# Convolution woven between projection units, norm chunks spread over up pairs, and the first two token tiles' GLU units by turns

### What does this kernel compute?

```python
for l in range(2):
    h = rmsnorm(x, mix_norm_g[l])                      # x (8, 4096, 1024) float32
    u = h @ w_in[l] + b_in[l]                          # 1024 -> 2560
    a_val, a_gate, g_b, g_c, v_sc = split(u, 5)        # 512 channels each
    a = causal_dwconv(a_val * sigmoid(a_gate), conv_a_w[l]) + conv_a_b[l]   # 31 taps
    a = silu(layernorm(a, ln_a_g[l], ln_a_b[l]))
    s = g_b * causal_dwconv(g_c * v_sc, conv_b_w[l])   # 3 taps
    x = x + concat([a, s]) @ w_out[l]                  # 1024 -> 1024
    h = rmsnorm(x, ffn_norm_g[l])
    gate, val = split(causal_dwconv(h @ w_up[l], conv_f_w[l]), 2)           # 3 taps, 2 x 2816
    x = x + (silu(gate) * val) @ w_down[l]
return rmsnorm(x, final_norm_g)
```

### Which lines change?

- The convolution is cut into four parts, one per 128 channels, which run behind units 4 to 7 of the last tile's projection, in PSUM banks 6 and 7; its weight buffers (four in place of three) lie over resident weights already used, and GpSimd clears them. The transposes back and the squares of the first LayerNorm follow at units 7 and 8.
- A layer's first output projection takes each LayerNorm chunk into six groups as it comes; its first two up pairs, and the first two units of layer 1's last projection, take each chunk of h into four groups side by side.
- n1's chunks are applied one per up pair (2 to 9) instead of two (2 to 5), and the woven projection units move to later pairs.
- In the first pass, units 0 to 3 of tiles 0 and 1 run by turns, then units 4 to 9 of tile 0 and of tile 1. Tile 1's norm is put between its first unit and tile 0's.

```diff
-NWB = 3
+NWB = 4
...
-A_AFTER = [6, 7, 8, 10, 11, 12, 14, 15, 16, 18]
+A_AFTER = [9, 10, 11, 12, 13, 15, 16, 17, 18, 19]
 STREAM = _stream()
 UNIT = {name: q for q, name in enumerate(STREAM)}
+FIRST_TWO = [(t, u) for u in range(4) for t in range(2)] + [(t, u) for t in range(2) for u in range(4, 10)]
+ORDER_A = FIRST_TWO + [(t, u) for t in range(2, 2 * NT) for u in range(10)]
+POS = {name: n for n, name in enumerate(ORDER_A)}
+GLU = {name: n for n, name in enumerate(name for name in ORDER_A if name[1] < 4)}
...
-DIRECT = [("n1", 0)] + [("n2", l * NT) for l in range(L)] + [("n1", (l + 2) * NT - 1) for l in range(L)]
+DIRECT = [("n1", 0), ("n1", 1)] + [("n2", l * NT) for l in range(L)] + [("n1", (l + 2) * NT - 1) for l in range(L)]
...
-        wbd = [big[:, O_ACC + k * 2048:O_ACC + (k + 1) * 2048].rearrange("p (m n) -> p m n", n=128) for k in range(NWB)]
+        wbd = [big[:, 8192 + k * 2048:8192 + (k + 1) * 2048].rearrange("p (m n) -> p m n", n=128) for k in range(NWB)]
...
-            sp.wait_ge(s_resA[9], 16)
+            sp.wait_ge(s_resA[8], 16)
...
+                if i == NT - 1:
+                    for k in range(NWB):
+                        pool.wait_ge(s_ain, 20 * i + 2 * k + 2)
+                        nc.gpsimd.memset(wbd[k][:], 0.0).then_inc(s_wz, 1)
...
-            def long_conv(l):
-                pe.wait_ge(s_at, 4 * NT * (l + 1))
-                for b in range(16):
-                    j = b // 4
+            def long_conv(l, j):
+                pe.wait_ge(s_at, 4 * (NT * (l + 1) - 1) + j + 1)
+                if j == 0:
+                    pe.wait_ge(s_t1, CHAIN["n1", NT * (l + 1) - 1] + 1)
+                    if l > 0:
+                        pe.wait_ge(s_t1, CHAIN["n2", NT - 1] + 1)
+                for b in range(4 * j, 4 * j + 4):
                     pe.wait_ge(s_bw, 16 * l + b + 1)
                     for hf in range(2):
-                        bank = (2 * b + hf) % 6
                         n = 32 * l + 2 * b + hf
-                        if 2 * b + hf >= 6:
-                            pe.wait_ge(s_bev, n - 5)
-                        else:
-                            left(NT * (l + 1) - 1, (8, 9, 7)[bank // 2], bank % 2)
+                        if 2 * b + hf >= 2:
+                            pe.wait_ge(s_bev, n - 1)
                         for q in range(4):
                             c = b % 4 * 8 + hf * 4 + q
                             m = (hf * 4 + q) * 2
-                            out = ps[:, bank, q * 128:(q + 1) * 128]
+                            out = ps[:, 6 + hf, q * 128:(q + 1) * 128]
                             nc.tensor.matmul(out, lhsT=wbd[b % NWB][:, m, :], rhs=aT[:, j, c, 2:2 + NBLK], start=True, stop=False)
                             mm = nc.tensor.matmul(out, lhsT=wbd[b % NWB][:, m + 1, :], rhs=aT[:, j, c, 1:1 + NBLK],
                                                   start=False, stop=True)
...
-                    pe.wait_ge(s_bev, 32 * (l + 1))
                     for oc in range(6):
+                        left(NT * (l + 1) - 1, (8, 9, 7)[(4 + oc) % 6 // 2], oc % 2)
                         part(oc, 4, True, False)
                     pe.wait_ge(s_var, g + 1)
                     fill(7, 16)
-                for oc in range(NCH):
+                    W = [slot("O", l, 0, u)[:, 0:2048].rearrange("p (c n) -> p c n", c=NCH) for u in range(3)]
+                    for c in range(4):
+                        pe.wait_ge(s_y, 4 * g + c + 1)
+                        for oc in range(6):
+                            mm = nc.tensor.matmul(ps[:, (4 + oc) % 6, :], lhsT=W[oc // 2][:, c, oc % 2 * 128:oc % 2 * 128 + 128],
+                                                  rhs=ac[:, c, :], start=False, stop=c == 3)
+                            if c == 3:
+                                mm.then_inc(s_out8, 1)
...
+            def first_pairs(g):
+                l = g // NT
+                W = [slot("U", l, 0, j)[:, 0:2048].rearrange("p (c n) -> p c n", c=NCH) for j in range(2)]
+                pe.wait_ge(s_r2, 8 * g + 6)
+                for c in range(NCH):
+                    pe.wait_ge(s_h2, 8 * g + c + 1)
+                    for n in range(4):
+                        mm = nc.tensor.matmul(ps[:, n, :], lhsT=W[n // 2][:, c, n % 2 * 128:n % 2 * 128 + 128],
+                                              rhs=h[1][:, c, :], start=c == 0, stop=c == NCH - 1)
+                        if c == NCH - 1:
+                            mm.then_inc(s_up, 1)
+            def first_units(gA):
+                W = [slot("A", 1, NT - 1, u)[:, 0:2048].rearrange("p (c n) -> p c n", c=NCH) for u in range(2)]
+                pe.wait_ge(s_r1, 8 * NT)
+                for n in range(2):
+                    left(gA - 1, 9, n)
+                for c in range(NCH):
+                    pe.wait_ge(s_h1, 8 * gA + c + 1)
+                    for u in range(2):
+                        for n in (1, 0):
+                            mm = nc.tensor.matmul(ps[:, pair(gA, u) + n, :], lhsT=W[u][:, c, n * 128:(n + 1) * 128],
+                                                  rhs=h[0][:, c, :], start=c == 0, stop=c == NCH - 1)
+                            if c == NCH - 1:
+                                mm.then_inc(s_ain, 1)
...
+            for i, u in FIRST_TWO:
+                inproj(i, u)
+                if (i, u) == (0, 0):
+                    stat("n1", 1, 0)
+                    fill(6, 4)
+                    stat("n1", 1, 1)
+                if (i, u) == (1, 8):
+                    stat("n1", 2, 0)
+                    stat("n1", 2, 1)
+            for i in range(2, NT):
                 for u in range(10):
                     inproj(i, u)
-                    if u == (3 if i > 0 else 4) and i + 1 < NT:
+                    if i == NT - 1 and 4 <= u <= 7:
+                        long_conv(0, u - 4)
...
+                    first_units(2 * NT - 1)
                     for u in range(10):
-                        inproj(2 * NT - 1, u)
+                        if u > 1:
+                            inproj(2 * NT - 1, u)
+                        if 4 <= u <= 7:
+                            long_conv(1, u - 4)
...
+            def take_conv(l, j):
+                for hb in range(8):
+                    n = 8 * j + hb
+                    act.wait_ge(s_bg, 32 * l + n + 1)
+                    nc.scalar.activation(out=aT[:, j, 4 * hb:4 * hb + 4, 2:2 + NBLK],
+                                         in_=ps[:, 6 + n % 2, :].rearrange("p (c b) -> p c b", c=4),
+                                         func=AF.Identity).then_inc(s_bev, 1)
...
             root("n1", 0)
-            for i in range(NT):
+            for c in range(NCH):
+                square("n1", 1, c)
+            for i, u in FIRST_TWO:
+                gate(i, u)
+                if (i, u) == (0, 0):
+                    root("n1", 1)
+                if 5 <= u <= 8:
+                    first_short(i, u - 5)
+                if i == 1 and 4 <= u <= 7:
+                    square("n1", 2, 2 * u - 8)
+                    square("n1", 2, 2 * u - 7)
+                if (i, u) == (1, 8):
+                    root("n1", 2)
+            for i in range(2, NT):
                 for u in range(10):
                     gate(i, u)
                     if 5 <= u <= 8:
                         first_short(i, u - 5)
-                    first = 0 if i > 0 else 1
-                    if first <= u <= first + 3 and i + 1 < NT:
-                        square("n1", i + 1, 2 * (u - first))
-                        square("n1", i + 1, 2 * (u - first) + 1)
-                    if u == (5 if i > 0 else 6) and i + 1 < NT:
+                    if i == NT - 1 and 4 <= u <= 7:
+                        take_conv(0, u - 4)
+                    if i == NT - 1 and u == 8:
+                        for j in range(4):
+                            square("ln", 0, j)
...
+            for i, u in FIRST_TWO:
+                if (i, u) == (1, 9):
+                    turn("n1", 2)
+                glue(i, u)
+                if (i, u) == (0, 0):
+                    turn("n1", 1)
+                    spread("n1", 1)
+                    apply("n1", 1, 0, 8)
+                if (i, u) == (1, 9):
+                    spread("n1", 2)
+                    apply("n1", 2, 0, 8)
+                if u >= 6:
+                    short_taps(i, u - 6)
+            for i in range(2, NT):
                 more = i + 1 < NT
                 for u in range(10):
-                    first = 6 if i > 0 else 7
+                    first = 6
                     if more and u == first:
                         turn("n1", i + 1)
                     glue(i, u)
...
                         apply("n1", i + 1, 3, 8)
                     if u > 6:
                         short_taps(i, u - 6)
+                    if not more and 3 <= u <= 6:
+                        for b in range(4 * u - 12, 4 * u - 8):
+                            conv_weights(0, b)
```

(124 more changed lines are left out.)

5 lines of the change are left out of this document (removed).

### What does the profiler show before the change?

One profiled execution on the slowest core, in us unless ns is written; L12 is line 12 of the kernel. 1 busy time (PEld: TensorE's weight loads), 2 busy tenths in 40 slices (PEclk: granted clock), 3 DMA queues, 4 the chain that ended last, 5 costly groups with the idle time before them and its releaser, 6 DMA issues.

```text
span 2833.1 us, 44849 instructions; the slowest of 8 cores (2827.3 to 2833.1 us)
## 1 busy us (share of the span) xinstructions
PE 2738.7 (97%) x12825; PEld 1240.8 (44%) x12825; DVE 1997.4 (71%) x2776; ACT 1367.2 (48%) x2747; POOL 1163.5 (41%) x1329
## 2 busy tenths in 40 slices
PE   7999889999999999999999997999999999999998
PEld 3444534444444444444444444444444444444443
DVE  5888767766758677676866636768686767777673
ACT  3555545544445444444544425545454545455352
POOL 2444125444253444435343301354444545444441
PEclk9999999999999999999999998999999999999999
DMA  7787466865757567574767671346464646555453
GB/s 168 141 144 147 95 150 166 229 199 179 217 152 220 167 204 197 167 227 149 217 177 215 195 225 65 120 143 213 149 204 154 197 153 198 183 173 190 165 193 112
DMA packets 141389, 492.81 MB, mean 174 GB/s; under 512 B 14848, under 2 KB 14976, under 8 KB 139648
## 3 DMA queue, kind: packets, MB, share of 16 engines
q1 hardware_dynamic: 120032, 375.64, 41.1%
q0 software_dynamic: 21120, 114.30, 19.1%
HBM read 509.81 MB, written 77.59 MB: 207 GB/s over the span
## 4 chain that ended last, share of the span: by engine, by line
PE 81%; DVE 9%; issue 6%; ACT 3%; DMA 1%; POOL 1%; DVEq 0%; SPq 0%; ACTq 0%; POOLq 0%
PE ps L780 34%; PE ps L799 21%; PE ps L700 17%; PE ps L738 8%; DVE big L1224 3%; DVE h L1108 2%; DVE xb L1108 1%; DVE big L1169 1%; ACT big L959 1%; DMA big<-wA 1%; ACT L892 1%; DMA xb<-xT 1%; DVE tmp L1140 0%; ACT L964 0%; DVE big L1157 0%
## 5 line engine op out<-in xcount | busy, mean ns | idle before, releaser
L780 PE MATMUL ps<-h,big 128*128 128x512 bf16 x5632 | 1247.2, 380 | 24.3 <-DVE big L1224 18.9
L1224 DVE SCALAR_TENSOR_TENSOR big<-ps,prm_sb,big 128x511 f32<-128x511 f32 (+1 forms) x1408 | 966.2, 745 | 255.4 <-ACT big L959 252.7
L780 PEld LDWEIGHTS ps<-h,big 128*128 128x128 bf16 x5632 | 547.9, 98 | 706.8 <-issue 59.5
L799 PE MATMUL ps<-big 128*128 128x512 bf16 x2816 | 615.6, 379 | 2.5 <-POOL big L492 2.5
L700 PE MATMUL ps<-h,big 128*128 128x512 bf16 x2560 | 575.4, 381 | 12.5 <-DVE h L1108 11.1
L534 POOL TENSOR_TENSOR big<-big,fx 128x4 f32<-128x4 f32 x352 | 118.6, 337 | 913.1 <-DVE big L1224 912.9
L959 ACT ACTIVATE big<-ps,prm_sb 128x512 f32<-128x512 f32 x704 | 477.8, 684 | 1.0
L492 POOL TENSOR_TENSOR big<-big 128x512 bf16<-128x512 f32 x352 | 460.9, 1311 | 16.6 <-ACT big L964 15.5
L799 PEld LDWEIGHTS ps<-big 128*128 128x128 bf16 x2816 | 275.3, 98 | 335.6 <-issue 4.0
L700 PEld LDWEIGHTS ps<-h,big 128*128 128x128 bf16 x2560 | 250.9, 98 | 324.3 <-issue 30.8
L888 ACT ACTIVATE sq<-xb 128x512 bf16<-128x512 f32 x320 | 194.0, 627 | 363.3 <-DVE xb L1210 227.2
(11 more groups left out here) (88 smaller groups left out, 1623.0 us busy)
## 6 DMA issues: line engine op xcount, KB each, us to landing
big<-sU SPq DMA_DIRECT2D x352, 512.0 KB, 4.7
big<-sD SPq DMA_DIRECT2D x256, 352.0 KB, 3.6
big<-sA SPq DMA_DIRECT2D x80, 512.0 KB, 6.6
big<-sO SPq DMA_DIRECT2D x64, 512.0 KB, 3.9
sU<-wU POOLq DMA_DIRECT2D x44, 512.0 KB, 10.5
xb<-xT SPq DMA_DIRECT2D x9, 2048.0 KB, 8.8
xM<-xb POOLq DMA_DIRECT2D x16, 1024.0 KB, 8.5
xb<-xM POOLq DMA_DIRECT2D x16, 1024.0 KB, 7.7
```

Source lines behind the costliest of these rows:

```text
L780: mm = nc.tensor.matmul(ps[:, j % 2 * 2 + s, :], lhsT=W[:, c, s * 128:(s + 1) * 128], rhs=h[1][:, c, :], start=c == 0, stop=c == NCH - 1)
L799: mm = nc.tensor.matmul(ps[:, oc % 4, :], lhsT=W[:, fc % 11 * 128:(fc % 11 + 1) * 128], rhs=gbuf[:, fc, :], start=fc == 0, stop=fc == NF - 1)
L1224: nc.vector.scalar_tensor_tensor(out=a[:, s, 2 - k:T], in0=ps[:, b + s, 0:T - 2 + k], scalar=pcol(l * PL + P_CFW + 6 * j + 3 * s + k), in1 ...
```

### What were the times without the change?

| what | value |
|---|---|
| time, median of 3 runs | 2833.82 us (2832.82 to 2861.72) |
| profiled execution: its own time | 2834.14 us |
| profiled execution: span of its slowest core (all: 2827.3 to 2833.1) | 2833.1 us |
| TensorE (PE) busy | 2738.7 us, 97% |
| VectorE (DVE) busy | 1997.4 us, 71% |
| ScalarE (ACT) busy | 1367.2 us, 48% |
| GpSimd (POOL) busy | 1163.5 us, 41% |
| chain that ended last, by engine | PE 81%, DVE 9%, issue 6%, ACT 3%, DMA 1%, POOL 1% |
| PE waited for DVE's third and fourth tap (L780 <- L1224) | 18.9 us in 52 waits |
| PE waited for convolution weights (L720 <- L1169) | 14.5 us in 4 waits |
| PE waited for a chunk of h (L700 <- L1108) | 11.1 us in 29 waits |

### Did it help?

About level: a run takes 0.42% more time than it did.

The changed kernel takes 2846.88 us (median of 20 executions) against 2833.78 us before (20): ratio 1.0042, 95% interval 1.0031 to 1.0052. It is 13 us slower. Each ratio is to the kernel before as it ran beside the experiment.

The account below looks back on a forecast made before the run. TensorE is busy 97% of the span, so only its idle and slowly clocked stretches can be won or lost. Terms: 2834 - 34 + 47 = 2847 us, stated as 2845; range 2808 to 2870.

Parts of the forecast that it names:

- First pass: After unit 0 of tiles 0 and 1, TensorE waits for tile 1's x, squares, gate, glue and norm: loses about 26 us.
- strongest way to the other side: Start of the kernel: x of tile 1 lands by 25 us, most of the first loss vanishes, time 2815 us.
- The term for tile 2's norm: First pass: tile 2's norm starts one unit before its use, losing 4 us more.
- Woven projection: Right after pair 9, seven matmuls don't cover the wait for the last n1 chunk: 2.5 us in each of seven tiles, 17 us.
- Convolution and output projection: Last projection units onward: statistics about 8 us earlier, in layer 1 about 12; output projection saves about 5 us per layer.
- Norm chunks one per pair: Up pairs: spreading the norm chunks gives perhaps 4 us fewer small waits.
- the first up pairs: Behind the output projection: they win 3.5 us and lose it at the next pair, as all four banks come free at once.

### Why was the prediction right, and where its terms were off?

The forecast was gains of 34 us and losses of 47, so 2847 us, and 2845 was said, the last 2 us without a reason; measured were 2846.9 us and a loss of 13. The main cause of the measured outcome is the order by turns in the first pass: with tiles 0 and 1 back in their old order, and all else of the change kept, the kernel took 2811.2 us, 35.5 us less than the changed kernel and 22.5 less than the kernel before.

**First pass, right in kind, 30 us forecast, 34.4 measured.** The step was that tile 1's x lands at about 42 us and TensorE, whose second unit now needs it, waits from 31 to 57. The trace shows it back at its units at 54.7, after waits of 12.05 us (until x had landed and was squared) and 9.88 us (until the first chunk of h). The two halves were taken apart: with x ahead of the nine weight transfers the kernel took 2834.3 us, 12.5 less, and only the first wait went; with the norm chain ahead of unit 0's gate and glue it took 2840.3 us, 6.5 less, and only the second shrank, to 3.62 us. If the two add up, which wasn't run, they are 19.0 of the 35.5 us; most of the rest is tile 2's, below. The forecast's strongest way to the other side, that with x there by 25 us most of the loss vanishes and the time is 2815 us, was priced wrongly: x was squared from 23.3 us, and 2834.3 us were measured. The Trainium skill, page "DMA: Bandwidth & Descriptors", section "Issuing engines are not separate DMA queues", says that transfers started by scalar, sync or gpsimd run on the same 16 DMA engines and interleave; the traces agree, as x, asked for by SyncE at 3.5 us, was used at 39.05 us beside GpSimd's weights and at 23.31 us without them.

The term for tile 2's norm was too small: 4 us were forecast, but from tile 1's to tile 2's last product of the short convolution 34.8 us became 46.3, in the kernels with either remedy too (46.2 and 46.4). TensorE waited 4.35 us at tile 2's first chunk, then ran 31 matmuls in 11.84 us, paced by the chunks and partly at 1.2 GHz: from 126 to 146 us the mean granted clock was 0.74, where it had been 1.00 for the 60 us before. The forecast left the clock out. Up to tile 2's last product (165.2 us, before 130.8; slowest cores) TensorE was idle 24 us more than in the kernel before (38.7 against 14.5) and busy 10 us more (126.5 against 116.3), while its mean granted clock fell from 0.95 to 0.88: from 55 to 66 us, right behind the two waits, it was 0.60.

**Woven projection, right.** Forecast: 2.5 us in each of seven tiles, since seven matmuls run while VectorE still has taps ahead of the last chunk. Measured: seven matmuls, then 2.3 to 2.6 us, 14.1 us in six tiles. With the units one pair later the kernel took 2828.0 us, 18.7 less. As a difference to the kernel before, the term is smaller: TensorE had waited 3.9 us for chunks of h in these six tiles already, so 10.2 us came on, and 4.0 us fewer waits for taps (2.8 against 6.8) leave the 6.2 us that the six tiles lost.

**Convolution and output projection, mis-sized.** Forecast were 8 us in layer 0 and 12 in layer 1 for earlier statistics, and 5 us per layer for the output projection, 30 in all; measured were 3.8 and 7.3, and 6.1 and 5.7, together 22.9. What took the rest was not tried. The convolution is no longer behind the projection but it isn't free: PE's waits of the changed kernel from 290 to 415 us are

```profile
PE ps L735 <- DVE big L1256: 3.9, 1, 3.9
PE ps L735 <- ACT aT L1041: 3.7, 10, 0.7
PE ps L804 <- DVE big L1311: 2.5, 1, 2.5
PE ps L770 <- ACT ac L1018: 1.8, 2, 1.3
```

3.9 us until VectorE has glued unit 3 and scattered the first weights, and 3.7 us because two banks let TensorE run only one group ahead of ScalarE's evictions. The third row is the up pair behind the first two, as forecast: all four banks come free at once, and what taking chunks into four groups saves (3.5 us in the forecast) is given back and a little more (this stage is 1.1 us longer in layer 0 and 0.7 in layer 1). The output projection gave its 5 us and a little more.

**Norm chunks one per pair, the term that failed.** Forecast was "perhaps 4 us" in the whole kernel; layer 1's seven tiles alone gained 13.5. With two chunks per pair again in layer 1 the kernel took 2859.5 us, 12.7 more. The rows were there: in the kernel before TensorE waited 18.9 us for taps in 52 waits, and a pair's four taps of 745 ns with two chunks of 858 are 4.7 us of VectorE against 3.45 us of TensorE. The forecast should have counted waits: four such pairs in a row, about five waits and 2 us per tile. With one chunk, 3.8 us, a wait remains in one place per tile.

**Luck in the sum.** That it came within 2 us owes much to errors of opposite sign. Against the forecast loss of 13 us the convolution and the output projection gave 7.1 us less, the first pass lost 4.4 more and the first up pairs 1.8, which makes 13.3 us worse; the spread chunks gave 9.5 us more (13.5 in layer 1 against 4) and layer 0's seven woven tiles lost 13.1 us in place of 17, which makes 13.4 us better.

**Tile 7 of layer 0** lost 6.9 us where 2.5 were forecast. The wait for h is 2.3 us of it (0.6 before); the down groups behind the last pairs wait 3.8 us for taps and for GpSimd's products (1.2 before), presumably since the last woven units now stand at pairs 18 and 19, and the clock fell twice: 0.58 granted from 1582 to 1586 us, right behind the wait for h, and 0.91 from 1662 to 1682, behind the waits of the down groups, where it was 1.00 in this tile before. With the units one pair later, which takes the wait for h away and leaves the last units where they are, tile 7 lost only 3.5 us and the down groups still waited 3.8 us: so the wait for h and the clock behind it were 3.4 us. How the other 3.5 divide wasn't tried.

### What carries over to other kernels?

Before an order is changed so that a second stream's data is used early, look up when that data lands and what stands in front of its norm on each engine's queue: sharing weights between two tiles had at most 0.9 us to win, since that is all that TensorE had waited for them, and it exposed 12 us of a transfer and 10 us of a chain that had been hidden, and 11.5 us more at the next tile, whose norm then started one unit before its use. Work spread evenly over an engine's queue is worth more than its busy share says (12.7 us in the kernel's time from eight instructions per tile moved, in layer 1 alone), but its consumer must move behind the last piece: a consumer one slot too early took back 18.7 us.

### What did the runs show of the hardware?

- Nine weight transfers asked for at 16.2 us held back a 2 MB transfer asked for at 3.5 us by some 16 us (x used at 39.05 instead of 23.31), and asking for the weights 7.6 us later cost TensorE nothing (it waited 1.9 us for weights in the changed kernel and 0.5 us with the weights asked for later).
- A switch of ScalarE's function set cost 1.28 us in this trace: squares end at 44.26, the table load fills 44.28 to 45.56, the tanh starts at 45.57. The Trainium skill, page "ScalarE: Activation LUTs", section "What ACT_TABLE_LOAD costs", gives about 1283 ns for the load, which agrees, and a drain of about 1380 ns with it, which doesn't show here; the measurement decides.
- TensorE waits once in each of the seven woven tiles, 2.56 us in the first and 2.31 in the others, on all eight cores. In tile 7 the clock fell to 1.2 GHz behind this wait on all eight (0.58 granted in the 4 us behind it, core 0). In the six tiles ahead of it it stayed at 2.4 GHz on six cores, fell twice on core 0 (0.50 from 576 to 579 us, 0.56 from 746 to 749) and once on core 5 (0.56 from 746 to 749). A wait of one length has no one price.
